# Moving the products of eight modulation blocks from TensorE to VectorE, ScalarE and GpSimd, in the front stage of a hybrid diffusion step

## The diff under test

The eight later blocks are cut into 16 halves of 256 columns, and a half into four pieces (two of the eight 128-row parts of the 1024 rows each) that rotate through three buffers. For each of the eight parts VectorE multiplies by the latent conditioning, one scalar a partition, and accumulates in fp32; ScalarE multiplies the same part in place by the context conditioning; GpSimd adds that up. What is left is a sum over the 128 partitions: ScalarE and GpSimd split the accumulator into three bf16 parts, and TensorE multiplies them by a 0/1 selector of two columns, 12 matmuls a half, accumulating in PSUM. The result stands as columns already, so the copy and the turn go. Each half begins inside VectorE's convolution or pooling, or between two of them. GpSimd's stores are interleaved with its additions. In the diff, "..." marks lines left out: declarations of tiles and semaphores, changed wait names, and context.

```diff
 NB, NB_FIRST = 12, 4
+MODC = 256
+NPIECE, NQ_BUF = 4, 3
...
-        def shared(name, shape):
+        def shared(name, shape, dt=F32):
...
+                with ExitStack() as short:
+                    km = Kit(nc, short, "shared")
+                    wq = km.sb("wq", [P, NQ_BUF, KD // NPIECE, MODC])
+                    mhi, mmid = km.sb("mhi", [P, 2, MODC], BF16), km.sb("mmid", [P, 2, MODC], BF16)
...
+        macc = zst[:, :].rearrange("p (v c) -> p v c", v=2)
...
 
+        def pool_count(h, n):
+
+            return (KD + 1) * h + n
+
+        def act_count(h, n):
+
+            return (KD + 2) * h + n
+
+        def dve_count(h, n):
+
+            return KD * h + n
+
...
-            half = 0
-
-            def load_half():
-                nonlocal half
-                if half >= NHALF:
-                    return
-                if half:
-                    sp.wait_ge(half_done, half)
-                else:
-                    sp.wait_ge(macro_done, 4 * NM)
-                n, part = NB_FIRST + half // 2, half % 2
-                sp.dma_start(whalf[:, :, :], w_ada[:, 4 * part:4 * part + 4, 512 * n:512 * n + 512]).then_inc(half_loaded, 16)
-                half += 1
+            piece = 0
+
+            def load_pieces(count):
+                nonlocal piece
+                while piece < min(count, NPIECE * NHALF):
+                    h, r, b = piece // NPIECE, piece % NPIECE, piece % NQ_BUF
+                    if piece >= NQ_BUF:
+                        before = piece - NQ_BUF
+                        sp.wait_ge(mod_pool, pool_count(before // NPIECE, 2 * (before % NPIECE) + 1))
+                    else:
+                        sp.wait_ge(macro_done, 4 * NM)
+                    at = 512 * NB_FIRST + MODC * h
+                    sp.dma_start(wq[:, b, :, :], w_ada[:, 2 * r:2 * r + 2, at:at + MODC]).then_inc(piece_loaded[b], 16)
+                    piece += 1
 
...
                 if j == 1:
-                    load_half()
+                    load_pieces(NQ_BUF)
                 if j >= 2:
-                    load_half()
-                    load_half()
-            while half < NHALF:
-                load_half()
-            sp.wait_ge(half_done, NHALF)
+                    load_pieces(2 * NPIECE * (j - 1) + NQ_BUF - NPIECE)
+            sp.wait_ge(sums_made, NHALF)
...
-            for t in range(8):
+            def store_conv(t):
                 store("conv", t, t % 2, acc, acc_stored[t % 2], (silu_done, t + 1))
-            for x, p in enumerate(POOLS):
-                store("pool", p, P_IN[p], acc, acc_stored[P_IN[p]], (p_done, x + 1))
+
+            def store_pool(x):
+                store("pool", POOLS[x], P_IN[POOLS[x]], acc, acc_stored[P_IN[POOLS[x]]], (p_done, x + 1))
+
+            def add_ctx(h):
+                for kk in range(1, KD):
+                    pool.wait_ge(mod_act, act_count(h, kk + 1))
+                    pool.tensor_tensor(macc[:, 0, :], wq[:, (NPIECE * h + kk // 2) % NQ_BUF, kk % 2, :], macc[:, 0, :], ALU.add
+                                       ).then_inc(mod_pool, 1)
+                    pool.wait_ge(mod_pool, pool_count(h, kk))
+                pool.wait_ge(mod_act, act_count(h, KD + 1))
+                pool.tensor_tensor(macc[:, :, :], macc[:, :, :], mhi[:, :, :], ALU.subtract).then_inc(mod_pool, 1)
+                pool.wait_ge(mod_act, act_count(h, KD + 2))
+                pool.wait_ge(mod_pool, pool_count(h, KD))
+                pool.tensor_tensor(mlo[:, :, :], macc[:, :, :], mmid[:, :, :], ALU.subtract).then_inc(mod_pool, 1)
+
+            store_conv(0)
+            store_conv(1)
+            for j in range(1, NB - NB_FIRST + 1):
+                if j == POOL_AT:
+                    store_conv(7)
+                add_ctx(2 * j - 2)
+                if j < POOL_AT:
+                    store_conv(j + 1)
+                add_ctx(2 * j - 1)
+                if j >= POOL_AT:
+                    store_pool(j - POOL_AT)
+            store_pool(3)
 
...
 
-            def mod_half(h):
-                pe.wait_ge(half_loaded, 16 * h + 16)
+            def mod_sum(h):
                 if h == 0:
-                    pe.wait_ge(dt_copied, 1)
-                elif h % 2 == 0:
-                    pe.wait_ge(row_copied, h // 2)
-                for kk in range(4):
-                    mm = pe.matmul(ps_block[STRIP * kk:STRIP * kk + STRIP, :], scond[:, 4 * (h % 2) + kk, :], whalf[:, kk, :],
-                                   start=(h % 2 == 0), stop=(h % 2 == 1))
-                mm.then_inc(half_done, 1)
+                    pe.wait_ge(sel_made, 6)
+                pe.wait_ge(mod_pool, pool_count(h, KD + 1))
+                if h % 2 == 0 and h:
+                    pe.wait_ge(mod_added, h // 2)
+                for m in range(2):
+                    for v in range(2):
+                        for x, part in enumerate((mhi, mmid, mlo)):
+                            mm = pe.matmul(ps_mod[:, 2 * (h % 2) + m, :], part[:, v, P * m:P * m + P], pick[:, v, :],
+                                           start=(v == 0 and x == 0), stop=(v == 1 and x == 2))
+                mm.then_inc(sums_made, 1)
...
-
-            def turn_row(n):
-                pe.wait_ge(row_copied, n + 1)
-                if n:
-                    pe.wait_ge(mod_added, n)
-                for m in range(4):
-                    tr = pe.matmul(ps_mod[:, m, :], zst[:, P * m:P * m + P], sel, start=True, stop=True)
-                tr.then_inc(row_turned, 1)
 
             pe.wait_ge(vectors_loaded, 16 * len(vecs))
...
                         turn_back(x)
-                    if m in (1, 3) and 1 <= j and h < NHALF:
-                        mod_half(h)
-                        h += 1
-                    if m == 2 and j >= 2 and j - 2 < NB - NB_FIRST:
-                        turn_row(j - 2)
+                    if 2 <= j < 2 + NB - NB_FIRST:
+                        if m == 2:
+                            mod_sum(2 * j - 4)
+                        elif m == NM - 1:
+                            mod_sum(2 * j - 3)
...
-            def row_out(n):
-                act.wait_ge(half_done, 2 * n + 2)
-                if n:
-                    act.wait_ge(row_turned, n)
-                else:
+            def scale_ctx(h):
+                if h == 0:
                     act.wait_ge(z_stored, 16 * (NM + 1))
-                act.activation(zst[:, :], ps_block, ACT.Copy).then_inc(row_copied, 1)
+                for kk in range(KD):
+                    piece = wq[:, (NPIECE * h + kk // 2) % NQ_BUF, kk % 2, :]
+                    act.wait_ge(mod_dve, dve_count(h, kk + 1))
+                    act.activation(piece if kk else macc[:, 0, :], piece, ACT.Copy, scale=scond[:, kk, 0:1]).then_inc(mod_act, 1)
+
+            def mod_parts(h):
+                act.wait_ge(mod_pool, pool_count(h, KD - 1))
+                act.wait_ge(sums_made, h)
+                act.activation(mhi[:, :, :], macc[:, :, :], ACT.Copy).then_inc(mod_act, 1)
+                act.wait_ge(mod_pool, pool_count(h, KD))
+                act.activation(mmid[:, :, :], macc[:, :, :], ACT.Copy).then_inc(mod_act, 1)
...
+                    if 2 <= j < 2 + NB - NB_FIRST:
+                        if m == 0:
+                            scale_ctx(2 * j - 3)
+                        elif m == 2:
+                            mod_parts(2 * j - 3)
                     if m == 3 and 1 <= j <= NB - NB_FIRST:
-                        row_out(j - 1)
+                        scale_ctx(2 * j - 2)
...
                     conv_silu(n - 1)
+                if 1 <= j <= NB - NB_FIRST:
+                    mod_parts(2 * j - 2)
...
+            def weigh_lat(h):
+                if h:
+                    dve.wait_ge(mod_pool, pool_count(h, 0))
+                else:
+                    dve.wait_ge(z_stored, 16 * (NM + 1))
+                for kk in range(KD):
+                    q = NPIECE * h + kk // 2
+                    if kk % 2 == 0:
+                        dve.wait_ge(piece_loaded[q % NQ_BUF], 16 * (q // NQ_BUF) + 16)
+                    piece, scale = wq[:, q % NQ_BUF, kk % 2, :], scond[:, kk, 1:2]
+                    if kk == 0:
+                        ins = dve.tensor_scalar(macc[:, 1, :], piece, scale, None, ALU.mult)
+                    else:
+                        ins = dve.scalar_tensor_tensor(macc[:, 1, :], piece, scale, macc[:, 1, :], ALU.mult, ALU.add)
+                    ins.then_inc(mod_dve, 1)
+                    dve.wait_ge(mod_dve, dve_count(h, kk + 1))
+
+            def conv(t, between=None):
...
                 for q in range(1, 5):
+                    if q == 3 and between is not None:
+                        weigh_lat(between)
                     at = W_CONV + 8 * q + t
                     ins = dve.scalar_tensor_tensor(out, u[:, b, U_CTX + q - 2:U_END + q - 2], g.cols[:, at:at + 1], out,
                                                    ALU.mult, ALU.add)
...
                     q = 1 - q
```

(47 more changed lines are left out.)

## The computation

```python
mod = silu(cond) @ w_ada + b_ada                 # cond: c_ctx or c; w_ada: 1024 x 6144
sh_a, sc_a, g_a, sh_m, sc_m, g_m = split(mod, 6)
h = rms_norm(x, norm_mix_g) * (1 + sc_a) + sh_a
proj = h @ w_in                                  # 1024 x 2080
u_pool, z, xbc, dt_raw = split(proj, ...)
y_pool = multiscale_pool(u_pool, pool_w, pool_scale)
xbc = silu(depthwise_conv5(xbc) + conv_b)
...                                              # two SSD scans over xbc, z and dt
x = x + g_a * (concat(y_pool, y_ssd) @ w_out)
h = rms_norm(x, norm_ffn_g) * (1 + sc_m) + sh_m
x = x + g_m * expert_choice_ffn(h)               # 16 experts
```

## Where the time went without the edit

| | before |
|---|---|
| time, median of 3 (lowest to highest) | 2206.56 us (2204.26 to 2206.68) |
| profiled execution: time, span | 2205.7 us, 2204.0 us |
| TensorE matmul busy | 2128.5 us (97%) |
| VectorE busy | 1365.7 us (62%) |
| ScalarE busy | 1004.9 us (46%) |
| GpSimd busy | 266.5 us (12%) |

### Profiler output for the unedited kernel

How to read it: one execution, slowest core, us unless ns; L and a number is a source line. 1 busy time by engine, 2 the same in 40 slices (tenths; PEclk the granted TensorE clock), 3 DMA queues, 4 the chain that set the end, 5 groups by cost and what they waited for, 6 DMA issues and landing times.

```text
span 2204.0 us, 39293 instructions
## 1 busy us (share of the span) xinstructions
PE 2128.5 (97%) x15410; PEld 1985.7 (90%) x15410; DVE 1365.7 (62%) x2128; ACT 1004.9 (46%) x1761; POOL 266.5 (12%) x366
## 2 busy tenths in 40 slices
PE   6899999998999999899999999999999999999996
PEld 4878888887788888789999999999999999999995
DVE  3758445335888897775556565655656565655665
ACT  4743222125555654344534444454445345444653
POOL 1200000003222221200000010001001000100113
PEclk9999999999999999999999999999999999999998
DMA  9733444367344443256756766665666567566885
GB/s 298 240 96 133 137 136 137 107 207 241 102 137 157 158 151 109 96 172 197 214 163 200 215 179 186 191 210 165 197 208 194 171 196 219 170 191 196 268 311 181
DMA packets 320973, 398.69 MB, mean 181 GB/s; under 512 B 11726, under 2 KB 273758, under 8 KB 319070
## 3 DMA queue, kind: packets, MB, share of 16 engines
q1 hardware_dynamic: 293230, 299.27, 42.6%
q0 software_dynamic: 22624, 88.62, 13.9%
q10 hardware_dynamic: 5024, 9.50, 1.2%
HBM read 320.74 MB, written 77.14 MB: 181 GB/s over the span
## 4 chain that ended last, share of the span: by engine, by line
PE 50%; DMA 3%; DVE 2%; ACT 1%; issue 1%; POOL 0%; POOLq 0%; ACTq 0%; DVEq 0%
PE experts_ps_r L2896 48%; PE experts_ps_o L2884 1%; DMA out_y_sample<-experts_xg_late 1%; PE experts_ps_x L2873 1%; DMA out_y_sample<-experts_xf 1%; ACT experts_whi L2977 0%; DMA out_y_sample<-experts_onehot 0%; ACT experts_junk L3011 0%; DMA x<-kept_yo,experts_idx 0%; PE experts_ps_i L2809 0%; DVE experts_wlo L3140 0%; DMA experts_xg_late<-x,experts_idx 0%; DVE experts_onehot L3165 0%; DVE kept_raw L3268 0%; POOL kept_raw L2776 0%
## 5 line engine op out<-in xcount | busy, mean ns | idle before, releaser
L3140 DVE TENSOR_TENSOR experts_wlo<-kept_raw,experts_whi 128x2048 fp32r<-128x2048 f32 x176 | 403.1, 2291 | 328.3 <-ACT experts_whi L2977 328.2
L2896 PE MATMUL experts_ps_r<-experts_xhi,experts_whi 128*128 128x272 f32 x2048 | 601.2, 294 | 3.7 <-DVE experts_wlo L3140 3.0
L2896 PE MATMUL experts_ps_r<-experts_xhi,experts_wlo 128*128 128x272 f32 x2048 | 593.5, 290 | 0.0
L2896 PE MATMUL experts_ps_r<-experts_xlo,experts_whi 128*128 128x272 f32 x2048 | 590.4, 288 | 0.0
L2896 PEld LDWEIGHTS experts_ps_r<-experts_xhi,experts_whi 128*128 128x128 f32 x2048 | 385.9, 188 | 4.6 <-issue 3.0
L2896 PEld LDWEIGHTS experts_ps_r<-experts_xlo,experts_whi 128*128 128x128 f32 x2048 | 386.6, 189 | 0.0
L2896 PEld LDWEIGHTS experts_ps_r<-experts_xhi,experts_wlo 128*128 128x128 f32 x2048 | 386.0, 188 | 0.0
L2977 ACT ACTIVATE experts_whi<-kept_raw 128x2048 fp32r<-128x2048 f32 x192 | 366.3, 1909 | 28.3 <-DMA kept_raw<-in_w_gate 23.0
L2896 PE MATMUL experts_ps_r<-experts_hhi,experts_whi 128*128 128x272 f32 x1024 | 297.7, 291 | 0.7 <-DVE experts_hlo L3337 0.7
L2896 PE MATMUL experts_ps_r<-experts_hhi,experts_wlo 128*128 128x272 f32 x1024 | 295.9, 289 | 0.0
L2896 PE MATMUL experts_ps_r<-experts_hlo,experts_whi 128*128 128x272 f32 x1024 | 295.8, 289 | 0.0
(11 more groups left out here) (551 smaller groups left out, 3299.7 us busy)
## 6 DMA issues: line engine op xcount, KB each, us to landing
kept_raw<-in_w_gate SPq DMA_DIRECT2D x64, 1024.0 KB, 6.2
kept_raw<-in_w_up SPq DMA_DIRECT2D x64, 1024.0 KB, 5.1
kept_raw<-in_w_down SPq DMA_DIRECT2D x64, 1024.0 KB, 5.1
shared_whalf<-in_w_ada SPq DMA_DIRECT2D x16, 1024.0 KB, 5.1
ssd_mz<-mixed SPq DMA_DIRECT2D x17, 768.0 KB, 8.5
mixed<-front_acc POOLq DMA_DIRECT2D x12, 1024.0 KB, 4.4
ssd_xs<-resid SPq DMA_DIRECT2D x17, 512.0 KB, 4.1
early_wa<-in_w_ada ACTq DMA_DIRECT2D x4, 2048.0 KB, 21.1
```

The lines of the kernel that those rows point to most:

```text
L2896: mm = pe.matmul(dst, w[:, c % RING, kk, cols], r[:, kk, :], start=(kk == 0 and q == 0), stop=(kk == KD - 1 and q == 2))
L3140: dve.tensor_tensor(wlo[:, c % RING, :, :], raw[:, c % RAW, :, :], whi[:, c % RING, :, :].bitcast(F32), ALU.subtract).then_inc(wlo_done, 1)
```

## Expected

TensorE was taken to set the pace in the front's steady columns, with later stages waiting for the front. 2206.6 us less 13 gained on TensorE plus 3 of its waits gave 2196.6; predicted 2196 us, range 2185 to 2211.

## On the chip

Slower: a run takes 2.6% more time than it did.

The changed kernel takes 2264.86 us (median of five, 2262.62 to 2266.56) against 2206.68 us before (2204.26 to 2208.26): a ratio of 1.026, 95% interval 1.025 to 1.028, slower by 58 us. The profiled execution took 2264.86 us, its span is 2263.1 us.

What follows compares the result with a forecast made beforehand.

Steps and rivals of the forecast that it cites:

- twelve small matmuls: TensorE, each of 16 added sums: twelve bf16 weight loads take about 0.7 us, in all 12 us.
- the fourth piece of a half: Four pieces, three buffers: fourth load starts only after three engines finish the first piece; 3 us estimated for a quarter MB.
- the passage from convolution to pooling: Where convolution passes to pooling, ScalarE and VectorE run late; 3 us of TensorE waits allowed.
- VectorE's idle time of 12.97 us: Steady columns: VectorE waits 12.97 us for the copy of TensorE's product; the added 11 to 12 us a column should fit.
- the gain of 13 us: TensorE, steady columns: 24.6 us of half blocks and row turns removed, 12 us of sums added, if sums are never late.
- the price of VectorE's share: VectorE, each column: 16 operations of about 0.3 us, 5 us; with load waits 5.5 to 6 us a half, 11 to 12 a column.
- the 3 us allowed for TensorE's waits: Added to the time for TensorE waiting where convolution passes to pooling, with VectorE nearly keeping up.
- The rival: Four-engine handshakes stretch each half to 8 us, VectorE needs 29 us a column, about 2220 us; slower by over 0.2% 0.14.

## Looking back

### Why the prediction was wrong

The prediction was 2196 us, range 2185 to 2211, with 71% for faster. The kernel takes 2264.86 us.

**The main cause.** The change took VectorE from an engine with 13 idle microseconds in a column of 27.0 us to the engine whose chain of work and waits sets the pace, at 33.4 us in the column read from the trace and 34.0 us on the mean of the eight columns. That it is VectorE and not the place of TensorE's sums is shown by the run in which TensorE made no sum inside the columns and only two behind them: 2264.94 us, with 51.2 us of waits for VectorE's weight split in place of 51.4 us for the parts. What makes VectorE's column long are two things that feed each other: GpSimd's additions, which hold VectorE up and are held up by it, and waits in a chain that has one half in flight at a time. With the pieces loaded only once and two accumulators, which takes most of the waits away, the kernel took 2243.0 us (21.8 less): over the eight columns VectorE was idle 44 us less, but busy 22 us more with the same operations. With the additions cut to 8 of 256 columns it took 2249.8 us (15.1 less): busy 22 us less, idle 5 us more. With both it took 2203.5 us (61.4 less, more than the 36.9 of the two alone), the time before. So the two together account for the whole loss. How much of the waits is due to the order of ScalarE's work, which stands between VectorE and GpSimd, no run separated.

**What was right.** About 3 us of a column leave TensorE (two half blocks of 1.06 us and a turn of 0.95 us), and the sums cost less than forecast: twelve small matmuls take about 0.5 us, not 0.7. Also right was that the fourth piece of a half waits for the first to be released: 37.8 us in all, at 2.8 us a load (3 estimated), and that the passage from convolution to pooling runs late: that column was the longest, with 38.2 us. VectorE's idle time of 12.97 us was indeed the room for the change: it is gone after it. But the gain of 13 us itself appeared in no run. The fastest, with narrow additions, pieces loaded once and two accumulators, took 2203.5 us beside 2204.9 us for the kernel before.

**The step that failed: the price of VectorE's share, "about 0.3 us" an operation and 11 to 12 us a column, and with it the 3 us allowed for TensorE's waits.** TensorE waited 51.4 us for the parts. Three terms of VectorE's share were too small or missing.
- An operation of 256 columns was scaled down from one of 2184 columns. It takes 0.48 us and starts 0.52 us after the one before; one of 2184 columns takes 2.49 us, and from these two I estimate that about 0.2 us of an operation do not shrink with the columns. The trace before had a row that showed it, seven operations of 272 columns in 3.30 us, 0.47 us each:

```profile
201.45 3.30 DVE L1184 SCALAR_TENSOR_TENSOR front_v_acum<-front_v_acum,front_nacum 128x272 f32<-128x272 f32 x7
```

- GpSimd was priced as if it ran for nothing beside VectorE. Beside its additions the same operations come 0.88 to 0.91 us apart, and in the column read the convolution takes 13.0 in place of 11.5 us, the weight split 1.75 in place of 1.23 us. The other way round, an addition of 0.80 us takes up to 2.97 us beside a convolution step, so the parts come late as well.
- The accumulator is free only after ScalarE and GpSimd have made the three parts in turn. That wait, 1.11 and 2.94 us in the column read, had no term.

So in the column read two halves cost 9.7 us of operations (5 allowed) and 7.7 us of waits, 17.5 us where 11 to 12 were allowed, and 2.0 us of slowed old work come on top. With the old work of 12.9 us and 0.9 us of waiting for the last copy that is 33 us. The first term alone would have fitted: in the kernel with narrow additions, pieces loaded once and two accumulators, VectorE makes the same 16 operations a column, and the column read there takes 25.6 us.

**The rival.** Handshakes that stretch a half to 8 us, 29 us a column, 2220 us: the right mechanism, given 14% for slower, and still too small. In the column read a half took 8.7 us, the old work 2.0 us more than before, and the last copy was waited for 0.9 us.

**The clock.** It fell to 0.88 to 0.91 of full speed on the mean in these columns, that is, part of the time at 1.2 in place of 2.4 GHz, because TensorE stood idle at the sums. That cost next to nothing: with dummy transposes in the waits it was 1.00 between 220 and 275 us and 0.94 between 275 and 330 us, and the kernel took 2262.6 us.

### What to carry to other kernels

An engine with idle time is no free engine: before work is moved there, price the whole column of the receiver, with short operations taken from short operations' rows, with what runs beside them, and with every wait of the chain that comes back to it. Work shared out between VectorE and GpSimd at the same time was not done by two full engines here: each held the other up, also on different tiles. VectorE's operations in the eight columns took 22 us more than with narrow additions on GpSimd. Two obstacles that feed each other show little when one is taken away: 21.8 and 15.1 us alone, 61.4 us together. Where a wait on the old bottleneck appears, move that wait away before blaming it: here it moved to the next one, to within 0.2 us.

### What the runs showed of the hardware that was not expected

- VectorE and GpSimd hold each other up. VectorE's operations of 256 columns with two data inputs in SBUF come 0.52 us apart alone, 0.88 to 0.91 us apart with GpSimd additions of 0.80 us (median) in flight. A GpSimd addition of 8 columns takes 0.20 us alone and 2.5 us beside a VectorE operation of 2.5 us on other tiles. A VectorE operation with one data input was held up too: with the pieces loaded once and two accumulators, the first product of a half took 0.34 us alone and 1.24 us while GpSimd made the low part of the half before it.
- After an idle stretch of 6.8 us TensorE came back at half clock. The windows of the changed kernel (start and end, us; busy us and count of PE, PEld, DVE, ACT and POOL; granted clock; DMA share; GB/s) show 1.00 before it, then 0.50, which is 1.2 in place of 2.4 GHz, and 1.00 again some microseconds later:

```profile
262.00:268.00 6.00, 6.00 (x27) 4.81 (x26) 3.54 (x4) 1.78 (x4) 3.24 (x3) 1.00 0.32 98
268.00:274.00 6.00, 0.65 (x3) 0.19 (x1) 5.90 (x6) 1.27 (x3) 4.44 (x3) 0.77 0.13 44
276.00:280.00 4.00, 4.00 (x13) 4.00 (x14) 2.98 (x5) 2.88 (x6) 2.82 (x4) 0.50 0.16 55
282.00:288.00 6.00, 6.00 (x36) 6.00 (x36) 5.03 (x5) 3.62 (x5) 3.71 (x3) 1.00 0.62 177
```
